# A decoder step on one core: part of the output projection's weights and two token tiles requested during the first query projection, and the first eight expert ids computed first

## What was changed

1. SyncE waits for the evacuation of tile 0's output projection instead of the last matmul of its query projection before it requests `h1[1]`. Half rows 0 to 3 of `w_out` then follow, each when a weight row of part 1 (k = 9 for the first two, k = 10 for the others) has been read; the sample tile's input follows after k = 12, written twice by one transfer instead of two; half rows 4 to 7 follow after the last matmul of part 1, and from row 8 on each waits for a half row to be read. There are eight first homes for half rows instead of six, at other addresses; from row 8 on, six.
2. The left operands of part 1 have tiles of their own (`qh`, `ql`) at other addresses than those of part 0.
3. Before the full top-16 of head 0, `first_eight` takes the top 8 of each half, their 64 sums and the top 8 of these, and gives the first 8 ids; GpSimd waits for them alone before round 0 and for the rest before round 8.

```diff
@@ -66,6 +66,7 @@
 RW = 528
 NG, ND, NW, NF, NH = 4, 4, 6, 7, 4
 NQ = 3
+NE = 8
 HELD = (KC - 2, KC - 1)
 RING = KC - len(HELD)
 SEEN = (META + P, TP)
@@ -237,6 +238,20 @@
 
         return RING * f + k if part == 2 else 2 * RING + KC * f + k
 
+    def half_home(r):
+
+        return (r, 0) if r < NE else ((r - NE) % NW, (r - NE) // NW + 1)
+
+    def half_read(eng, r):
+
+        n = r - 2 * RING
+        if n < 0:
+            eng.wait_ge(S["wk_used"], 2 * (KC - 1) + r + 1)
+        elif n % KC == KC - 1:
+            take(eng, ("wq", 2, 2 * (n // KC) + 1))
+        else:
+            eng.wait_ge(S["wk_used"], 2 * (KC - 1) + 2 * RING + n - n // KC + 1)
+
     def tail_sync(sp, out):
 
         def full_rows(w, part, rows_=range(KC)):
@@ -247,22 +262,22 @@
                     full_read(sp, n - NF)
                 sp.dma_start(raw_row(n)[:], w[P * k:P * k + P, :]).then_inc(wf_in[n % NF], 16)
 
-        def weight_rows(w, part):
+        def weight_rows(w, part, since=0, until=TOTAL):
 
             for f, k in ((f, k) for f in range(2) for k in range(KC)):
                 if part == 2 and k in HELD:
                     continue
                 r = ring_row(part, f, k)
-                last = r - NW - 2 * RING
-                if r < NW:
+                if not since <= r < until:
+                    continue
+                if r < 4:
+                    full_read(sp, 2 * KC - 7 + r // 2)
+                elif r < NE:
                     full_read(sp, 2 * KC - 1)
-                elif last < 0:
-                    sp.wait_ge(S["wk_used"], 2 * (KC - 1) + r - NW + 1)
-                elif last % KC == KC - 1:
-                    take(sp, ("wq", 2, 2 * (last // KC) + 1))
                 else:
-                    sp.wait_ge(S["wk_used"], 2 * (KC - 1) + 2 * RING + last - last // KC + 1)
-                sp.dma_start(wk[r % NW][:], w[P * k:P * k + P, HD * f:HD * f + HD]).then_inc(wk_in[r % NW], 16)
+                    half_read(sp, r - NE if r < NE + NW else r - NW)
+                s = half_home(r)[0]
+                sp.dma_start(wk[s][:], w[P * k:P * k + P, HD * f:HD * f + HD]).then_inc(wk_in[s], 16)
 
         def broadcast(dst, src, done):
 
@@ -285,11 +300,14 @@
         full_rows(a["peer_wq"][0], 1, range(KC // 2))
         sp.dma_start(kT12[:], a["keys"].rearrange("d (n k) -> d n k", n=2 * PH)).then_inc(S["keys_in"], 16)
         full_rows(a["peer_wq"][0], 1, range(KC // 2, KC))
-        take(sp, ("wq", 0, 3))
+        evacuated(sp, ("wo", 0, 3))
         sp.dma_start(h1[1][:], xp[P:2 * P]).then_inc(S["xr_in"], 16)
-        for n in range(2):
-            sp.dma_start(h1[2][TS * n:TS * n + TS, :], xs).then_inc(S["xr_in"], 16)
-        weight_rows(a["w_out"][0], 2)
+        weight_rows(a["w_out"][0], 2, 0, 4)
+        full_read(sp, 2 * KC - 4)
+        twice = bass.AP(tensor=xs.tensor, offset=xs.offset, ap=[[0, 2], [D, TS], [1, D]])
+        sp.dma_start(h1[2][:], twice).then_inc(S["xr_in"], 16)
+        weight_rows(a["w_out"][0], 2, 4, NE)
+        weight_rows(a["w_out"][0], 2, NE)
         weight_rows(a["peer_wq"][0], 3)
         row = a["final_norm_g"]
         sp.dma_start(gf[0:1, :], row.rearrange("(a n) -> a n", a=1)).then_inc(S["gf_in"], 16)
@@ -366,6 +384,7 @@
             key = ("wo", "wq")[part % 2]
             if part < 2:
                 outs = [open_bank((key, 0, d)) for d in range(4)]
+                high, low_ = ((lh, ll), (qh, ql))[part]
                 if part == 0:
                     pe.wait_ge(S["lhs_lo"], 1)
 
@@ -374,9 +393,9 @@
                     n = KC * part + k
                     pe.wait_ge(S["wk_lo"], n + 1)
                     cols = slice(512 * d, 512 * d + 512)
-                    pe.matmul(outs[d][:], lh[:, k, :], wfh[n % NH][:, cols], start=(k == 0), stop=False)
-                    pe.matmul(outs[d][:], ll[:, k, :], wfh[n % NH][:, cols], start=False, stop=False)
-                    mm = pe.matmul(outs[d][:], lh[:, k, :], wfl[n % NF][:, cols], start=False, stop=(k == KC - 1))
+                    pe.matmul(outs[d][:], high[:, k, :], wfh[n % NH][:, cols], start=(k == 0), stop=False)
+                    pe.matmul(outs[d][:], low_[:, k, :], wfh[n % NH][:, cols], start=False, stop=False)
+                    mm = pe.matmul(outs[d][:], high[:, k, :], wfl[n % NF][:, cols], start=False, stop=(k == KC - 1))
                     if k == KC - 1:
                         close(mm)
                     elif d == 3:
@@ -410,8 +429,9 @@
                         weights = [held[HELD.index(k)][:, HD * f + 512 * d:HD * f + 512 * d + 512] for d in range(2)]
                     else:
                         r = ring_row(part, f, k)
-                        pe.wait_ge(wk_in[r % NW], 16 * (r // NW + 1))
-                        weights = [wk[r % NW][:, 512 * d:512 * d + 512] for d in range(2)]
+                        s, turn = half_home(r)
+                        pe.wait_ge(wk_in[s], 16 * (turn + 1))
+                        weights = [wk[s][:, 512 * d:512 * d + 512] for d in range(2)]
                     for n in range(2):
                         for d in range(2):
                             mm = pe.matmul(outs[n][d][:], lhs[n][:, k, :], weights[d], start=(k == 0), stop=(k == KC - 1))
@@ -577,7 +597,7 @@
                         evacuate(("xt", t, q), x2T[t][:, 4 * q:4 * q + 4, :])
                     else:
                         b = take(act, ("xt", 0, q))
-                        nc.scalar.copy(lh[:, 4 * q:4 * q + 4, :], b[:].rearrange("p (n w) -> p n w", n=4)).then_inc(S["lhs_hi"], 1)
+                        nc.scalar.copy(qh[:, 4 * q:4 * q + 4, :], b[:].rearrange("p (n w) -> p n w", n=4)).then_inc(S["lhs_hi"], 1)
                     if q % 2:
                         beside()
             if g == 0:
@@ -640,7 +660,11 @@
             ids = expert2 if t == 2 else expert[t]
             for j in range(ROUNDS[t]):
                 r = FIRST[t] + j
-                if t < 2 and j % PK == 0:
+                if r == 0:
+                    pool.wait_ge(S["e_first"], 1)
+                elif r == PK // 2:
+                    pool.wait_ge(S["e_done"], 1)
+                elif t < 2 and j % PK == 0:
                     pool.wait_ge(S["e_done"], PH * t + j // PK + 1)
                 if r >= NG:
                     row_used(pool, r - NG)
@@ -671,10 +695,12 @@
 
         def head_step(t, h, u):
 
+            first = t == 0 and h == 0
             if u < 2:
-                if h % 2 == 0 and u == 0:
-                    evacuated(dve, ("pS", t, h // 2))
-                top_pair(best[:, u, :], besti[:, u, :], sc[t][:, 2 * h + u, :])
+                if not first:
+                    if h % 2 == 0 and u == 0:
+                        evacuated(dve, ("pS", t, h // 2))
+                    top_pair(best[:, u, :], besti[:, u, :], sc[t][:, 2 * h + u, :])
                 next_pair(best[:, u, :], besti[:, u, :], sc[t][:, 2 * h + u, :])
             elif u == 2:
                 link(nc.vector.tensor_tensor(cand[:].rearrange("p (k j) -> p k j", k=PK), rows3(best[:, 0, :]), cols3(best[:, 1, :]), ALU.add))
@@ -690,10 +716,33 @@
                 key_of(0)
             else:
                 key_of(1)
-                nc.vector.scalar_tensor_tensor(expert[t][:, PK * h:PK * h + PK], slot[:, 0, :], float(NK), slot[:, 1, :], ALU.mult, ALU.add).then_inc(S["e_done"], 1)
+                new = PK // 2 if first else 0
+                nc.vector.scalar_tensor_tensor(expert[t][:, PK * h + new:PK * h + PK], slot[:, 0, new:PK], float(NK), slot[:, 1, new:PK], ALU.mult, ALU.add).then_inc(S["e_done"], 1)
                 dve.wait_ge(S["gate_exp"], PH * t + h + 1)
                 link(nc.vector.reciprocal(gsum[t][:, h:h + 1], gsum[t][:, h:h + 1]))
                 nc.vector.tensor_scalar(gate[t][:, h, :], gate[t][:, h, :], gsum[t][:, h:h + 1], None, ALU.mult).then_inc(S["gate_done"], 1)
+
+        def first_eight():
+
+            few = PK // 2
+            rows8 = lambda v: v.rearrange("p (k a) -> p k a", a=1).to_broadcast([P, few, few])
+            cols8 = lambda v: v.rearrange("p (a k) -> p a k", a=1).to_broadcast([P, few, few])
+            grid = cand[:, 0:few * few]
+            evacuated(dve, ("pS", 0, 0))
+            for u in range(2):
+                top_pair(best[:, u, :], besti[:, u, :], sc[0][:, u, :])
+            link(nc.vector.tensor_tensor(grid.rearrange("p (k j) -> p k j", k=few), rows8(best[:, 0, 0:few]), cols8(best[:, 1, 0:few]), ALU.add))
+            link(nc.vector.tensor_copy(bestf[:, :, 0:few], besti[:, :, 0:few]))
+            top_pair(sums, pair, grid)
+            link(nc.vector.tensor_scalar(place[:, 0, 0:few], pair[:, 0:few], 3, None, ALU.logical_shift_right))
+            link(nc.vector.tensor_scalar(place[:, 1, 0:few], pair[:, 0:few], 7, None, ALU.bitwise_and))
+            link(nc.vector.tensor_copy(placef[:, :, 0:few], place[:, :, 0:few]))
+            hits = equal[:, 0:few, 0:few]
+            for n in range(2):
```

(20 more changed lines are left out.)

## The computation

```python
def peer_block(x, wq, k1, k2, U, V):
    qq = (x @ wq).reshape(N, PEER_H, 2, PEER_DQ // 2)
    s1 = einsum('nhd,hkd->nhk', qq[:, :, 0], k1)
    s2 = einsum('nhd,hkd->nhk', qq[:, :, 1], k2)
    v1, i1 = top_k(s1, 16)
    v2, i2 = top_k(s2, 16)
    cand = (v1[..., :, None] + v2[..., None, :]).reshape(N, PEER_H, 256)
    sc, ci = top_k(cand, 16)
    e = take(i1, ci // 16) * 128 + take(i2, ci % 16)
    g = softmax(sc)
    act = gelu(einsum('nd,nhjd->nhj', x, U[e]))
    return einsum('nhj,nhjd->nd', g * act, V[e])

h = h + mixed @ w_out
h = h + peer_block(rmsnorm(h, norm2_g), peer_wq, k1, k2, U, V)
y = rmsnorm(h, final_norm_g)
```

## The kernel as it stood

| | before |
|---|---|
| median of 3 runs | 2426.19 us (2425.74 to 2431.82) |
| profiled execution | 2430.42 us, span 2428.4 us |
| PE / DVE / ACT / POOL busy | 83% / 58% / 28% / 16% |
| DMA | 841.77 MB, mean 347 GB/s |
| of that, gathers (q0) | 671.11 MB, 65.6% of 16 engines' span |
| the other transfers (q1) | 169.33 MB, 20.2% |
| chain that ended last | PE 44%, DMA 40% (gathers 38%), DVE 8%, issue 4%, ACT 4% |

### Profiler output for the unedited kernel

One profiled execution on the slowest core, in us unless ns is written; L12 is line 12 of the kernel. 1 busy time (PEld: TensorE's weight loads), 2 busy tenths in 40 slices (PEclk: granted clock), 3 DMA queues, 4 the chain that ended last, 5 costly groups with the idle time before them and its releaser, 6 DMA issues.

```text
span 2428.4 us, 20926 instructions
## 1 busy us (share of the span) xinstructions
PE 2020.5 (83%) x7406; PEld 1128.4 (46%) x7406; DVE 1420.4 (58%) x2257; ACT 669.5 (28%) x1560; POOL 377.4 (16%) x368
## 2 busy tenths in 40 slices
PE   6999999997887888878889878777777777777776
PEld 5998899984773333333333433323222222212221
DVE  4434444555784676785545577777777544544444
ACT  4333432333661121221111223222222211211112
POOL 0000000010001222122222222121111112221121
PEclk9999999988898999989989989999999999999999
DMA  6535444437969999999999999999999999999997
GB/s 196 179 125 163 157 128 136 139 118 228 412 255 415 425 401 425 415 379 414 421 407 422 415 424 400 427 428 427 427 425 423 418 430 428 413 430 428 428 428 308
DMA packets 154819, 841.77 MB, mean 347 GB/s; under 512 B 11319, under 2 KB 97139, under 8 KB 108171
## 3 DMA queue, kind: packets, MB, share of 16 engines
q0 software_dynamic: 46080, 671.11, 65.6%
q1 hardware_dynamic: 108636, 169.33, 20.2%
HBM read 830.19 MB, written 10.21 MB: 346 GB/s over the span
## 4 chain that ended last, share of the span: by engine, by line
PE 44%; DMA 40%; DVE 8%; issue 4%; ACT 4%; SPq 0%; ACTq 0%; DVEq 0%; POOL 0%; POOLq 0%
DMA rows_in<-in_peer_uv,expert 38%; PE bank L330 15%; PE bank L1267 6%; PE bank L1268 6%; PE bank L1269 6%; DVE rows_in L734 5%; PE bank L417 3%; PE bank L1245 1%; ACT diag L526 1%; PE bank L377 1%; PE bank L378 1%; PE bank L379 1%; ACT dots L519 1%; ACT dots L513 1%; PE bank L1455 1%
## 5 line engine op out<-in xcount | busy, mean ns | idle before, releaser
L330 PE MATMUL bank<-rows_in,diag 128*128 128x512 f32 (+1 forms) x2312 | 1096.0, 619 | 332.5 <-ACT diag L526 332.3
L734 DVE CUSTOM_DVE_ANT_0 rows_in<-rows_in,x2n 128x2048 f32<-128x2048 f32 x320 | 733.4, 2292 | 626.7 <-DMA rows_in<-in_peer_uv,expert 626.2
L330 PEld LDWEIGHTS bank<-rows_in,diag 128*128 128x128 f32 (+1 forms) x2312 | 406.7, 184 | 1007.5 <-ACT diag L526 520.3
L647 POOL DMA_INDIRECT rows_in<-in_peer_uv,expert x320 | 350.0, 1094 | 1458.9 <-PE bank L330 1132.6
L513 ACT ACTIVATE dots<-dots 128x1 f32<-128x1 f32 x320 | 64.9, 203 | 1232.6 <-DVE dots L734 1232.6
L1267 PE MATMUL bank<-xnh,wh 128*128 128x336 f32 (+2 forms) x912 | 290.3, 318 | 4.5 <-DVE wl L1790 4.5
L1268 PE MATMUL bank<-xnl,wh 128*128 128x336 f32 (+2 forms) x912 | 286.0, 314 | 0.0
L1269 PE MATMUL bank<-xnh,wl 128*128 128x336 f32 (+2 forms) x912 | 285.8, 313 | 0.0
L1790 DVE TENSOR_TENSOR wl<-wring,wh 128x2048 fp32r<-128x2048 f32 (+1 forms) x57 | 130.1, 2284 | 235.2 <-ACT wh L1556 235.2
L1556 ACT CAST wh<-wring 128x2048 fp32r<-128x2048 f32 (+1 forms) x57 | 108.1, 1899 | 302.4 <-PE bank L1269 215.2
L1267 PEld LDWEIGHTS bank<-xnh,wh 128*128 128x128 f32 (+1 forms) x912 | 171.5, 188 | 12.8 <-issue 10.9
(11 more groups left out here) (314 smaller groups left out, 1389.2 us busy)
## 6 DMA issues: line engine op xcount, KB each, us to landing
wring<-in_w_in SPq DMA_DIRECT2D x28, 2048.0 KB, 8.3
wf<-in_peer_wq SPq DMA_DIRECT2D x16, 1024.0 KB, 7.7
wk<-in_peer_wq SPq DMA_DIRECT2D x32, 512.0 KB, 10.6
wf<-in_w_out SPq DMA_DIRECT2D x14, 1024.0 KB, 10.0
wk<-in_w_out SPq DMA_DIRECT2D x28, 512.0 KB, 10.3
kT<-in_keys_t SPq DMA_DIRECT2D x16, 512.0 KB, 7.5
vpage<-in_cache_v SPq DMA_DIRECT2D x16, 512.0 KB, 7.5
rows_in<-in_peer_uv,expert POOLq DMA_INDIRECT x320, 12.2
```

The lines of the kernel that those rows point to most:

```text
L330: mm = pe.matmul(accs[t][d][0:w, :], diag[(sums_by(r) - 1) % ND][:, 0:w], rows_in[r % NG][:, D + 512 * d:D + 512 * d + 512], start=(r == 0 ...
L647: nc.gpsimd.indirect_dma_start(out=rows_in[r % NG][:], out_offset=None, in_=UV_DR, in_offset=bass.IndirectOffsetOnAxis(ap=ids[:, j:j + 1], ...
L734: nc.vector.tensor_tensor_reduce(u, u, x2n[t][:], 1.0, 0.0, ALU.mult, ALU.add, dots[t % 2][:, j:j + 1]).then_inc(S["dot_done"], 1)
```

## Forecast, written ahead of the run

The prediction took DMA bytes as the bound from the first gather on (424 GB/s). From 2426.2 us it took 9.9 us for bytes moved into the hole and 1 us near 728 us: 2415.3, predicted 2415.5 us, range 2410 to 2422.

## Measured

New time over old: 1.0056, so slower.

The changed kernel takes 2442.11 us (median of 10 runs, 2434.34 to 2454.06) against 2430.23 us of the kernel before: a ratio of 1.0056, 95% interval 1.0042 to 1.0070. It is slower by about 12 to 14 us, where 10.9 us of gain were forecast. The profiled execution took 2445.39 us, its span is 2443.5 us. Bytes are the same, 841.77 MB.

The account below looks back on a forecast made before the run.

Parts of the forecast that it names:

- a hole of 20.7 us: Before the first gather, five slices of 6.5 us from 704 us on: transfer time lacking against 424 GB/s, 20.7 us.
- The step that failed: In the hole before the first gather: two inputs and four half rows, 4.2 million bytes at 424 GB/s, gain 9.9 us.
- the two inputs (1 MB each): Inputs of both tiles, requested at 721.75 us before the change, move into the hole as part of 4.2 million bytes.
- Total bytes stay: Whole kernel: the change leaves the total of bytes moved as it was.
- The ids: Top-16 before the first gather: 8 of 16 ids first, on 64 instead of 256 sums, saves 4 to 5 us.
- the first gather was issued: Start of the gathers: at about 725 us instead of 730.66 us, 5 to 6 us sooner.
- the earlier ids are no gain of their own: Near 728 us: earlier ids give DMA work when half rows run out, perhaps 1 us, no second gain of 5 to 6.
- the early requests: Two inputs and four half rows requested earlier, in the hole from 704 us on: gain 9.9 us.
- The rival named in the prediction: Early rounds: TensorE and four gather buffers dissolve the head start, new order costs rounds, 2429 us; within 0.3% 0.19, slower 0.04.

## Looking back

### Why the prediction was wrong

The kernel is bound by DMA bytes from the first gather on, and the forecast of 2415.5 us was a sum of bytes: two inputs and four half rows, 4.2 MB, move into a hole of 20.7 us in which the DMA engines had next to nothing to do. Measured 2442.1 us against 2430.2 us. The main cause is the one edit that the sum took as free: the sample tile's input, written twice by one transfer instead of two. Made two transfers again, with all else as changed, the kernel took 2420.4 us, 21.7 us less and 0.9965 (0.9947 to 0.9982) of the kernel before; made one transfer in the kernel before, that edit alone took 2460.1 us, 30.8 us more.

- **The step that failed** is the charge of 1 MB at the full 424 GB/s for the sample input ("the two inputs (1 MB each)", "Total bytes stay"), which is 2.5 us. The bytes stayed, the rate did not. The access pattern's outermost count is 2, and the transfer took 49.4 us from issue to landing. It ended with two completion signals where the transfer of tile 1's input has 16, and when nothing was left but what waited on these engines, mostly two packets were in flight, the DMA share was 0.13 of 16 engines and the rate 53 GB/s: two engines of 26.5 GB/s each. The Trainium skill, "DMA: Bandwidth & Descriptors", section "Rules for kernel authors", says that "a leading zero-stride broadcast of c copies" confines a DMA to at most c engines; this trace agrees.
- **Not the repetition.** With 128 different rows in the same two blocks the kernel took 2443.0 us and the landing 49.6 us. With four blocks of 32 rows it took 2432.4 us, and four late signals end the transfer after 29.8 us. The cost goes with the number of blocks: 21 us for two, 11.5 us for four, each against the version with two plain transfers.
- **How one transfer delays the rest.** All later transfers have a part on the same two engines, and a gather or half row has landed only when its last part has. In the changed kernel half rows 4 to 7 had 14 of their 16 signals by 733.7 us and the last two at 767.6 to 772.3 us; the fourth gather had 14 by 759.4 us and the last at 767.8 us. With two plain transfers the last signal of a gather came at most 1.5 us after the fourteenth, up to 900 us.
- **Why it costs about 20 us.** Two engines carry 524 KB each instead of 66 KB: 458 / 26.5 = 17.3 us of extra work on just these. For four engines the same sum gives 197 / 26.5 = 7.4 us, against 11.5 measured, so this estimate is a lower bound. Part of the rest may be that the other engines slowed down too: a gather packet of 16 KB took 0.78 us (median, 740 to 756 us) where it took 0.62 us in the kernel before; why, and what that costs, is open.
- **Not VectorE's wait.** The profile put 31.8 us of idle VectorE down to the sample input. With that wait moved behind 16 steps the kernel took 2444.9 us, no less: the gathers then landed every 10 us instead of every 5 to 6, their last two signals up to 10.0 us behind the other 14, and DMA moved 362 GB/s from 732 to 900 us.
- **The rest of the forecast held.** With two plain transfers the stretch from 704 to 732 us moved 281 against 113 GB/s, and the gain was 8.3 to 8.8 us where 10.9 were forecast, which lies within the interval of either (5.3 to 11.9 and 4.4 to 12.9 us). The ids took 4.9 us where 4 to 5 were estimated, and the first gather was issued at 725.3 us where about 725 was forecast. That the earlier ids are no gain of their own was right too. But the forecast put 9.9 of its 10.9 us down to the early requests and about 1 to the ids, and the two cannot be split so: requests alone took 2427.0 us beside 2429.2 of the kernel before, the first eight ids alone 2429.2, both together 2420.9.
- **The rival named in the prediction**, early rounds paced by TensorE and the gather buffers, would have given 2429 us. It explains neither time: the measured one is 13 us over that, and with two transfers those rounds ran at 428 GB/s.

The version with the early requests, the first eight ids and two sample transfers beats both kernels: 2420.9 us, 0.9964 (0.9951 to 0.9978) of the kernel before.

### What to carry to other kernels

Price a transfer by the shape of its access pattern and not by its bytes: merging two transfers of 64 rows into one with a leading dimension of 2 cost 21 to 31 us here. In a stage bound by DMA, a transfer that sits on few engines delays all that share them, and moving the wait for it later gave nothing back here. When one transfer takes several times as long as others of its size, compare when the first and the last parts of its neighbours land. When early work is moved into a hole, see what fills the hole's end too: early requests and an earlier first gather were worth 8 us together and 0 to 2 us apart.

### What the hardware showed unexpectedly

The DMA share is no measure of throughput. From 732 to 756 us the changed kernel shows a share of 1.00 at 356 GB/s, the kernel before 1.02 at 425 GB/s; with VectorE's wait moved later, it is 0.95 at 362 GB/s over 168 us. The share adds up the time that packets take, and packets of one size took longer: a gather's 16 KB took 0.78 us (median, 740 to 756 us) instead of 0.62 us, and 0.98 us from 732 to 740 us with the transfer in four blocks. Why packets on the uncrowded engines slow down, no run here shows.

TensorE's granted clock fell to 0.50, its lower level of 1.2 GHz, by 740 us, while TensorE was idle from 734 to 769 us in the changed kernel, and was back at 0.99 in the stretch from 772 us:

```profile
736.00:740.00 4.00, 0.00 (x0) 0.00 (x0) 0.00 (x0) 0.00 (x0) 0.00 (x0) 0.75 1.02 407
740.00:744.00 4.00, 0.00 (x0) 0.00 (x0) 0.00 (x0) 0.00 (x0) 0.00 (x0) 0.50 1.04 337
...
768.00:772.00 4.00, 2.88 (x4) 1.36 (x5) 3.83 (x11) 0.85 (x4) 0.00 (x0) 0.50 0.13 51
772.00:776.00 4.00, 4.00 (x11) 1.85 (x10) 3.83 (x11) 1.69 (x6) 0.94 (x1) 0.99 0.06 25
```

```profile
769.12 8.59 PE L348 MATMUL bank<-rows_in,diag 128*128 128x512 f32 x16 [34.98 <-ACT diag L546]
...
780.98 3.60 PE L348 MATMUL bank<-rows_in,diag 128*128 128x512 f32 x8
```

The first 16 matmuls after the idle time took 8.59 us, where eight of the same form at the upper level took 3.60 us. That makes an estimate of 8.59 - 2 x 3.60 = 1.4 us for the low clock, little beside the 20 us of the DMA.
